# Wide fp32r scores in two half-height passes, and key and query splits placed by DMA, in a hybrid decoder step

## The chip, the cores and the metric

The kernel runs on one core of a Trainium2 chip. Its time is the device time in microseconds of one execution; a kernel's time is the median of its runs. The engines are TensorE (PE; its weight loads are listed as PEld), VectorE (DVE), ScalarE (ACT), GpSimd (POOL) and SyncE (SP), which issues most of the DMA transfers.

## What is computed

One layer of a hybrid trunk for a prompt of 1024 tokens and for 8 x 4 sample tokens: a projection of the normalised input, then a convolution group, a pooling group and an attention group with three branches, then the output projection, a SwiGLU block and two more normalisations. The stage that matters here is the attention of the prompt. Cut from the reference, for one tile of 128 queries:

```python
s = jnp.einsum('bqgrd,bngd->bgrqn', q, kc) * scale + tbl[...]     # compressed blocks
s = jnp.einsum('bqgrd,bgqmd->bgrqm', q, kg) * scale + bias        # selected blocks
s = jnp.einsum('bqgrd,bkgd->bgrqk', q, kw) * scale + tbl[...]     # window of 512
p = masked_softmax(s, mask)
o = jnp.einsum('bgrqk,bkgd->bqgrd', p, vw)                        # each branch with its own p and v
```

There are 8 heads of 64 channels in 2 key groups g of 4 heads r. With 1024 tokens every block is among the 16 selected ones, so the selected branch (br = 1) is causal attention over all keys up to the tile, and the window branch (br = 2) is a band of up to 640 keys.

## The kernel before

The prompt's attention goes over query tiles i = 0 to 7. In each, the groups of ORDER (line 129) follow one another: (g 0, br 1), (g 0, br 2), the compressed branch of both g, (g 1, br 1), (g 1, br 2). A group of br 1 or 2 has four jobs, one for each head; a job is 128 queries against w keys, with w = 128 (i + 1) for br 1 and at most 640 for br 2 (g_width, line 150). Jobs over 512 columns take two PSUM banks and are called wide here: 64 of them, all at i = 4 to 7. steps() (line 170) sets the order on all engines: a step gives one score job to TensorE and, three groups later (LAG), the tiles of an old group, each turned by four transposes (turn, line 845) and multiplied with the values (p_values, line 989).

Each engine works in order and waits on semaphores. For a job TensorE waits for its PSUM bank (exp_done), writes the scores (p_score, line 969), VectorE adds the bias and finds the maximum (p_biased_max, line 1775), ScalarE takes the exponential (p_exp, line 1364), VectorE scales by the reciprocal of the sum and the gate (weigh_head, line 1833), TensorE turns the probabilities and ScalarE copies them out of PSUM (line 1280).

Scores have nearly fp32 precision by splitting: a number is the sum of its fp32r rounding (high) and the rest (low). A head has only 64 channels, so the stationary tile qS holds the high part of a query in one half of the 128 rows and the low part in the other; kH holds the high part of the keys in both halves and kL the low part in both. Two full passes over the keys (lines 985 and 986) then give all four products. A wide job makes them on each half of its columns, four passes of w / 2.

POOL makes the splits while the attention runs: for each tile split_keys (line 2112) has four copies of 64 x 256 and four subtractions, split_queries (line 2127) for each g a copy and a subtraction of 64 x 512. It chains them one after the other, waits until TensorE no longer needs the tile's old contents, and signals k_split and q_split, on which TensorE waits at the first job of each (i, g).

Ahead of this stage stands the sample's attention (six jobs, lines 890 to 965), ahead of that the compression of keys (line 883: 64-row matmuls for the two g, in two PSUM banks) and kv_turn (line 813), which turns each token tile of keys and values by six transposes of 128 rows and one of 24. SP's queue, after the last cache pages (load_pages, line 607), waits at line 628 until all prompt scores are done and then loads what the output projection needs.

Of the kernel before, what the change touches and what calls it, by code (L numbers as in the profile page):

```python
# [14 lines left out]
F32 = mybir.dt.float32  # L15
F32R = mybir.dt.float32r
I32 = mybir.dt.int32
ALU = mybir.AluOpType
# [3 lines left out]
P = 128  # L22
D = 1024
T = 1024
NB, NS = 8, 4
TS = NB * NS
TT = T + TS
NT = T // P
# [3 lines left out]
CONV_W, POOL_W, NH, HD, KVH = 256, 256, 8, 64, 2  # L32
# [118 lines left out]
def g_width(n):  # L151
    i, _, br = GROUPS[n]
    return 8 * i + 7 if br == 0 else P * (i + 1) if br == 1 else P * min(i + 1, 5)


def g_tiles(n):

    return [0] if GROUPS[n][2] == 0 else list(range(0, g_width(n), P))
# [32 lines left out]
def score_places():  # L191

    places, last, at = [], [0] * 4, 0
    for k, (n, r) in enumerate(JOBS):
        wide = g_width(n) > 512
        at += at % 2 if wide else 0
        mine = [at % 4, at % 4 + 1] if wide else [at % 4]
        places.append((at % 4, max(last[b] for b in mine)))
        at += len(mine)
        for b in mine:  # L200
            last[b] = k + 1
    return places


PLACES = score_places()
ZTILES = [CONV_W, 0, CONV_W + P, P, OFF_POOL, OFF_POOL + P]
KINDS = [0, 1, 2, 4, 3, 5]
NU = len(ZTILES) + GQ + len(KINDS) + 1
# [75 lines left out]
def build(nc, A, out):  # L284
    ctx = ExitStack()
    with ctx:
# [3 lines left out]
        def at(name, shape, offset, dt=F32):  # L290
            return nc.alloc_sbuf_tensor_at(name, shape, dt, offset=offset)
# [67 lines left out]
        lastT = stin[0:32, :, :]  # L359


        kH = at("kH", [P, 2, KVH, T], M_L, F32R)
        kL = at("kL", [P, 2, KVH, T], M_L + 16384, F32R)
        pages = at("pages", [P, 8, NPG, 256], M_L)
        probTb = at("probTb", [P, NPT, 512], 158720)
        kcT = at("kcT", [P, KC_N - 1], 164864)
# [10 lines left out]
        WP = (64, T, 5 * P)  # L377
        wide = at("wide", [P, 2, GQ, WP[1]], 168960)
        narrow = at("narrow", [P, 2 * GQ * (WP[2] + WP[0])], 201728)
        qS = at("qS", [P, KVH, GQ, P], 224256, F32R)  # L380
        kcBD = at("kcBD", [P, P], 228352)
        small2 = at("small2", [P, 64], 228864)
        psums = [small2[:, 4 * k:4 * k + 4] for k in range(4)]
# [19 lines left out]
        def p_scores(n, r):  # L403

            b, w = PLACES[JOB[n, r]][0], g_width(n)
            if GROUPS[n][2] == 0:
                return bank[b]
            o = 512 * (b % 2) if w <= 512 else 512 - w // 2
            return scores[b // 2][:, o:o + w]

        def page_slot(pj, b):
# [32 lines left out]
            "const_in pack_in table_in table4_in gain_in x_in0 x_in1 x_in2 x_in3 x_in4 x_in5 x_in6 x_in7 x_in8 state_in z_in0 z_in1 z_in2 chan_in poolw_in "  # L444
            "tri_in table_mm table_ev stab_mm stab_ev fvec_ev fvec_out btab_in tsel_done prep "
            "sq_done ms_done rstd_done xn_done turn_x evac_xa evac_xd state_turn state_ev "
            "z_mm zH_done zL_done sig_done glu_done uq_ev kv_ev kvt_mm kvt_a kvt_d perm_done valid_done last_out "
            "dve pool pairsum pool_d conv_done mean_mm yc_done sq2_done var_mm std_done norm_done silu_in lin_done "
            "mix_done pool_mm newcols_done last_turn last_ev stores pzero "
            "late_zero turn_fill turn_drain page_in0 page_in1 page_in2 page_in3 cmpw_in0 cmpw_in1 cmpw_in2 cmpw_used cmp_half cmp_sum cmp_ev posr_in "  # L450
            "gate_mm gate_ev qbd_done score_mm score_in exp_done sum_read cmp_scaled turn_drain_d probT_used keys_used out_done rec_done scaled o_ev v_pad k_split q_split prob_zero "
            "x2_in0 x2_in1 x_pad mixH_done mixL_done raw_in0 raw_in1 wH_done wL_done unit_mm third_mm out_ev rest_ev "
            "acc_done moment_mm sd_done inv_done t_done silu_done up_scaled hid_done aH_done aL_done y_add gain2_in gain3_in "
            "lraw_in0 lraw_in1 lH_done lL_done last_mm y_last back_turn x_add sq_y accf_done ms3 rstd3 y_done_d y_done_a y_out").split()
# [59 lines left out]
        def _(sp):  # L514
# [110 lines left out]
            for pj in range(1, 4):  # L625
                load_pages(pj)

            sp.wait_ge(s["score_mm"], NSJ + NJ)

            def raw(w, par):  # L630

# [65 lines left out]
        def _(pe):  # L697
# [271 lines left out]
            def p_score(n, r):  # L969
                i, g, br = GROUPS[n]  # L970
                pe.wait_ge(s["exp_done"], NSJ + PLACES[JOB[n, r]][1])
                sc, w = p_scores(n, r), g_width(n)
                if br == 0:
                    for q in range(GQ):
                        mm = pe.matmul(sc[:, P * q:P * q + P], qT[:, q, P * i:P * i + P], kcBD[:, :], start=True, stop=True)
                else:
                    if br == 1 and r == 0:
                        pe.wait_ge(s["k_split"], i + 1)
                        pe.wait_ge(s["q_split"], 2 * i + g + 1)
                    k0 = 0 if br == 1 else P * (i + 1) - w  # L980
                    half_w = w if w <= 512 else w // 2
                    for c in range(0, w, half_w):
                        cols = slice(k0 + c, k0 + c + half_w)

                        pe.matmul(sc[:, c:c + half_w], qS[:, g, r, :], kH[:, br - 1, g, cols], start=True, stop=False)  # L985
                        mm = pe.matmul(sc[:, c:c + half_w], qS[:, g, r, :], kL[:, br - 1, g, cols], start=False, stop=True)
                mm.then_inc(s["score_mm"], 1)

            def p_values(n, x):
# [511 lines left out]
        def _(dve):  # L1501
# [187 lines left out]
            for kv, dst in ((0, ckT), (1, cvT)):  # L1689
# [3 lines left out]
                else:  # L1693
# [1 line left out]
                dve.tensor_copy(dst[:, :, NB * 32:NB * 32 + T // STRIDE], keysC[:, kv, 0:T].rearrange("p (n l) -> p l n", l=STRIDE)  # L1695
                                ).then_inc(s["perm_done"], 1)
            dve.wait_ge(s["kvt_d"], NT + 1)
            dve.tensor_scalar(kvtok[:, 0, KVC:KVC + NH], kvtok[:, 0, KVC:KVC + NH], cpk[:, C_VA:C_VA + 1], None, ALU.mult
                              ).then_inc(s["valid_done"], 1)

            for b_ in range(NB):
                key = ("cp", b_, 1)
# [72 lines left out]
            def p_biased_max(n, r):  # L1775
                i, g, br = GROUPS[n]
                w, h = g_width(n), GQ * g + r
                m = min(w, 256)
                job, sc = NSJ + JOB[n, r], p_scores(n, r)
                low = sc[:, w - m:w]  # L1780
                dve.wait_ge(s["score_mm"], job + 1)
                if br == 2 and i >= 4:
                    link(dve.tensor_tensor(sc[:, 0:P], sc[:, 0:P], tri[:, :], ALU.add))
                least = 3.0e38
                if w > m:
                    least = far[:, job % 2:job % 2 + 1]
                    link(dve.tensor_reduce(least, sc[:, 0:w - m], AX, ALU.min))
                dve.wait_ge(s["exp_done"], job - 3)
                dve.tensor_tensor_reduce(out=low, in0=low, in1=btab[:, h, 256 - m:], scale=1.0, scalar=least, op0=ALU.add,
                                         op1=ALU.min, accum_out=nmax[:, job % 4:job % 4 + 1]).then_inc(s["score_in"], 1)  # L1790
# [199 lines left out]
        def _(pool):  # L1990
# [109 lines left out]
                pool.memset(kvtok[:, 0:NT, c + HD:c + HD + P], 0.0).then_inc(s["v_pad"], 1)  # L2100
            pool.wait_ge(s["cmpw_used"], 4)
            pool.memset(pcmp, 0.0).then_inc(s["prob_zero"], 1)
            pool.wait_ge(s["probT_used"], PUNIT[("P", 2, 1)] + 1)
            count = [step[0]]

            def in_turn(op):

                count[0] += 1
                op.then_inc(s["pool"], 1)
                pool.wait_ge(s["pool"], count[0])  # L2110

            def split_keys(i):

                cols = slice(P * i, P * i + P)
                for g in range(KVH):
                    gp, other = slice(HD * g, HD * g + HD), slice(HD * (1 - g), HD * (1 - g) + HD)
                    in_turn(pool.tensor_copy(kH[gp, :, g, cols], keysT[gp, :, cols]))
                    in_turn(pool.tensor_copy(kH[other, :, g, cols], keysT[gp, :, cols]))
                for g in range(KVH):
                    gp, other = slice(HD * g, HD * g + HD), slice(HD * (1 - g), HD * (1 - g) + HD)  # L2120
                    for half in (gp, other):
                        op = pool.tensor_tensor(kL[half, :, g, cols], keysT[gp, :, cols], kH[gp, :, g, cols].bitcast(F32),
                                                ALU.subtract)
                        in_turn(op)
                pool.engine_nop().then_inc(s["k_split"], 1)

            def split_queries(i, g):

                gp, other = slice(HD * g, HD * g + HD), slice(HD * (1 - g), HD * (1 - g) + HD)
                q = qT[gp, :, P * i:P * i + P]  # L2130
                if i:
                    pool.wait_ge(s["score_mm"], NSJ + LASTJOB[GROUPS.index((i - 1, g, 2))] + 1)
                in_turn(pool.tensor_copy(qS[gp, g, :, :], q))
                in_turn(pool.tensor_tensor(qS[other, g, :, :], q, qS[gp, g, :, :].bitcast(F32), ALU.subtract))
                pool.engine_nop().then_inc(s["q_split"], 1)

            split_keys(0)
            split_queries(0, 0)
            split_queries(0, 1)
            for n, (i, g, br) in enumerate(GROUPS):  # L2140
                if g == 0 and br == 1 and i + 1 < NT:
                    pool.wait_ge(s["score_mm"], NSJ + LASTJOB[n] + 1)
                if (g, br) == (0, 1) and i + 1 < NT:
                    split_keys(i + 1)
                elif (g, br) == (0, 2):
                    if i + 1 < NT:
                        split_queries(i + 1, 0)
                elif (g, br) == (1, 2) and i + 1 < NT:
                    split_queries(i + 1, 1)
            pool.wait_ge(s["score_mm"], NSJ + NJ)  # L2150
            pool.memset(xs[0][:, NT, :], 0.0).then_inc(s["x_pad"], 1)
            pool.wait_ge(s["o_ev"], NT)
# [80 lines left out]
```

## Time and profile before

| | |
|---|---|
| median of 3 runs | 1519.06 us (1518.69 to 1521.65) |
| profiled execution: its time, its span | 1515.96 us, 1514.1 us |
| TensorE busy in the span | 1451.6 us (96%) |
| VectorE, ScalarE, GpSimd busy | 770.9, 478.1, 266.5 us |
| prompt's attention, first score to last values | about 343.8 to 600 us |
| mean granted TensorE clock | 0.986 |

The span is the profiled execution from its first to its last instruction; 1.9 us of its time lie outside. Times in the rows are microseconds from the span's start. An instruction on TensorE is listed from its start to a modelled end, and the next may start while it runs, so the distance between two starts says what a matmul costs in a row of them.

### The profile page before, as it was taken

The numbers are of one execution on the slowest core, as the hardware profiler recorded it, in microseconds if no ns is written. First come the engines' busy times: TensorE is split into PE (matmuls) and PEld (weight loads), VectorE is DVE, ScalarE is ACT, GpSimd is POOL, SyncE is SP. The second block draws the span as 40 slices with busy tenths as digits, with TensorE's granted clock in tenths as the row PEclk, the third lists the DMA queues.
The fourth block names the chain that finished last, engine by engine and source line by source line (L and its number), as shares of the span: only waits on it lengthen the run. The fifth ranks groups of instructions, "written<-read, shape, count | busy, mean of one in ns | idle before, by whom it ended". The sixth has DMA issues, their size and how long they took to land.

```text
span 1514.1 us, 22130 instructions
## 1 busy us (share of the span) xinstructions
PE 1451.6 (96%) x8743; PEld 1330.3 (88%) x8743; DVE 770.9 (51%) x1535; ACT 478.1 (32%) x961; POOL 266.5 (18%) x336
## 2 busy tenths in 40 slices
PE   6999999888999999899999999999999999999996
PEld 6999988556666666699999999999999999999996
DVE  5499933217988776322433343434253444435257
ACT  5122124235676666422221121111121112112123
POOL 2114102124322200034220000010101101010105
PEclk9999999998999999999999999999999999999998
DMA  8731115900000001133110202112020202112012
GB/s 204 192 78 30 44 31 142 311 9 1 1 1 1 1 1 43 30 85 98 56 43 19 68 26 63 49 35 77 11 74 15 74 21 64 35 53 62 23 49 115
DMA packets 147127, 88.49 MB, mean 58 GB/s; under 512 B 34370, under 2 KB 142873, under 8 KB 146945
## 3 DMA queue, kind: packets, MB, share of 16 engines
q1 hardware_dynamic: 144529, 78.22, 18.4%
q0 software_dynamic: 2496, 8.88, 2.2%
q8 instruction: 69, 1.13, 0.3%
q14 instruction: 33, 0.27, 0.1%
HBM read 78.33 MB, written 13.19 MB: 60 GB/s over the span
## 4 chain that ended last, share of the span: by engine, by line
PE 82%; DVE 8%; SPq 3%; DMA 3%; ACT 2%; issue 2%; POOL 0%; POOLq 0%; DVEq 0%; ACTq 0%
PE psA L1033 16%; PE psB L1033 16%; PE psC L1033 16%; PE psD L1005 7%; DVE ybuf L1621 4%; PE psC L700 4%; DMA zraw<-in_w_in 2%; PE psD L700 2%; PE psA L751 2%; PE psA L1062 2%; PE psC L1062 2%; PE psB L1062 2%; PE psB L751 2%; PE psC L751 2%; PE psB L985 1%
## 5 line engine op out<-in xcount | busy, mean ns | idle before, releaser
L2172 POOL TENSOR_TENSOR hid<-hid,rstdB 128x352 f32<-128x352 f32 x66 | 74.8, 1164 | 628.9 <-ACT hid L1458 628.9
L1397 ACT CAST wH<-wraw 128x1024 fp32r<-128x1024 f32 (+1 forms) x132 | 86.8, 658 | 259.8 <-PE psC L1033 176.3
L1005 PE MATMUL psD<-probTb,kvtok 128*128 128x512 f32 x264 | 135.0, 594 | 3.2 <-ACT featT L1389 3.1
L1853 DVE TENSOR_TENSOR wL<-wraw,wH 128x1024 fp32r<-128x1024 f32 (+1 forms) x132 | 107.3, 813 | 44.1 <-ACT wH L1397 44.1
L1033 PE MATMUL psB<-gH,wH 128*128 128x352 f32 x352 | 113.7, 323 | 0.0
L1033 PE MATMUL psA<-gH,wH 128*128 128x352 f32 x352 | 113.7, 323 | 0.0
L1033 PE MATMUL psC<-gH,wH 128*128 128x352 f32 x352 | 113.5, 322 | 0.0
L1033 PE MATMUL psA<-gH,wL 128*128 128x352 f32 x352 | 113.2, 322 | 0.0
L1033 PE MATMUL psA<-gL,wH 128*128 128x352 f32 x352 | 113.1, 321 | 0.0
L1033 PE MATMUL psB<-gH,wL 128*128 128x352 f32 x352 | 113.1, 321 | 0.0
L1033 PE MATMUL psB<-gL,wH 128*128 128x352 f32 x352 | 112.9, 321 | 0.0
L1033 PE MATMUL psC<-gL,wH 128*128 128x352 f32 x352 | 112.8, 321 | 0.0
L1033 PE MATMUL psC<-gH,wL 128*128 128x352 f32 x352 | 112.8, 320 | 0.0
L1621 DVE SCALAR_TENSOR_TENSOR ybuf<-glu,convw,ybuf 128x1296 f32<-128x1296 f32 x60 | 103.3, 1765 | 0.7
L1908 DVE TENSOR_TENSOR hid<-psA,rstdB 128x352 f32<-128x352 f32 x44 | 21.0, 520 | 161.2 <-PE psB L1033 161.2
L1916 DVE TENSOR_TENSOR hid<-psB,hid 128x352 f32<-128x352 f32 x22 | 11.5, 525 | 167.3 <-PE psC L1033 167.3
L1458 ACT ACTIVATE hid<-hid 128x352 f32<-128x352 f32 x66 | 29.9, 499 | 205.5 <-DVE hid L1908 205.5
L1280 ACT COPY probTb<-psC 128x512 f32<-128x512 f32 (+2 forms) x104 | 58.8, 566 | 46.0 <-PE psC L700 45.4
L1462 ACT CAST aH<-hid 128x352 fp32r<-128x352 f32 x66 | 31.5, 487 | 122.8 <-DVE hid L1916 121.8
L1033 PEld LDWEIGHTS psA<-gL,wH 128*128 128x128 f32 x352 | 66.4, 189 | 0.0
L1033 PEld LDWEIGHTS psA<-gH,wH 128*128 128x128 f32 x352 | 66.0, 188 | 0.2
L1033 PEld LDWEIGHTS psB<-gL,wH 128*128 128x128 f32 x352 | 66.2, 188 | 0.1
(427 smaller groups left out, 3958.2 us busy)
## 6 DMA issues: line engine op xcount, KB each, us to landing
wraw<-in_w_gu SPq DMA_DIRECT2D x44, 512.0 KB
wraw<-in_w_down SPq DMA_DIRECT2D x80, 128.0 KB
zraw<-in_w_in SPq DMA_DIRECT2D x12, 512.0 KB
xa<-in_x_prompt SPq DMA_DIRECT2D x8, 512.0 KB, 8.4
pages<-in_cache_cmp_kv SPq DMA_DIRECT2D x32, 128.0 KB, 2.3
xs<-in_x_prompt SPq DMA_DIRECT2D x8, 512.0 KB, 3.7
out_y_prompt<-xo SPq DMA_DIRECT2D x8, 512.0 KB, 3.6
out_new_win_sample<-in_cache_win_kv POOLq DMA_DIRECT2D x1, 4064.0 KB, 22.6
```

The lines of the kernel that those rows point to most:

```text
L700: return pe.transpose(dst, src, ident[0:n, 0:n])
L751: mm = pe.matmul(bank[3 * (m % 2) + n][:, 0:w], wt[:, m % 2, k, :], mv[:, k, c0:c0 + w], start=(k == 0 and wt is zH and mv is xH), stop=(k ...
L1005: mm = pe.matmul(o, kvtok[:, kt, vc:vc + P], pt, start=first, stop=((g, br) == ORDER[-1] and x == len(g_tiles(n)) - 1))
L1033: mm = pe.matmul(bank[3 * par + n][:, 0:cw], wt[:, par, k, :], mv[:, k, at:at + cw], start=(k == 0 and mv is mH and wt is wH), stop=(k == ...
L1062: mm = pe.matmul(b[:, 0:cw], wt[:, par, k, :], mv[:, k, c0:c0 + cw], start=False, stop=(k == KD - 1 and wt is wL))
L1280: op = sc_.copy(dst, srcfn(bank[turn_bank(u)]))
L1397: sc_.copy(wH[:, par, 0:nk, :], wraw[:, par, 0:nk, :]).then_inc(s["wH_done"], 1)
L1458: sc_.activation(hid[:, n, :], hid[:, n, :], ACT.Silu).then_inc(s["silu_done"], 1)
L1462: sc_.copy(aH[:, par, x // 2, at:at + cw], hid[:, n, :]).then_inc(s["aH_done"], 1)
L1621: op = dve.scalar_tensor_tensor(out=y, in0=x, scalar=w, in1=y, op0=ALU.mult, op1=ALU.add)
L1853: dve.tensor_tensor(wL[:, par, 0:nk, :], wraw[:, par, 0:nk, :], wH[:, par, 0:nk, :].bitcast(F32), ALU.subtract).then_inc(s["wL_done"], 1)
L2172: pool.tensor_tensor(hid[:, n, :], hid[:, n, :], rstdB[:, c0:c0 + cw], ALU.mult).then_inc(s["up_scaled"], 1)
```

## The change

Keys are split once, in two operations of POOL before the prompt's attention: the high part goes to keysH, and the low part takes the keys' own place (keysT). Queries are rounded to qH at once; their low part qL is made tile by tile, eight subtractions behind one wait. SP then copies within SBUF by DMA: load_keys builds kS, in which one half of the rows holds the high part of the keys and the other half the low part, with the halves exchanged from one block of 512 columns to the next; load_queries builds, for each of 16 units (i, g), a tile with qH in both halves and one with qL in both. Three such query slots exist; a load waits until the scores of the unit three before it are done. split_done, k_in, q_in0 to q_in2 replace k_split and q_split.

A job of up to 512 columns still has two full passes: qH against kS, qL against kS. A wide job is cut at the end of the block of 512 (low_width), and its scores are placed so that the cut falls on the border of the two PSUM banks. The first pass (qH) has all 128 rows on each part. The second (qL) uses only the 64 rows that hold the high part of the keys: rows 0 to 63 for the part in the one block, rows 64 to 127 for the part in the other, the shorter part first; the product of the two low parts is left out there. Both end on semaphores of their own (low_mm, score_mm), and VectorE waits for both.

```diff
+def low_width(n):
+
+    return 512 - (P * (GROUPS[n][0] + 1) - g_width(n))
@@ SP @@
+            def load_queries(u):
+                i, g = u // 2, u % 2
+                sp.wait_ge(s["split_done"], i + 2)
+                if u >= 3:
+                    last = (GROUPS.index(((u - 3) // 2, (u - 3) % 2, 2)), GQ - 1)
+                    sp.wait_ge(s["score_mm"], NSJ + JOB[last] + 1)
+                    if last in WIDE:
+                        sp.wait_ge(s["low_mm"], WIDE[last] + 1)
+                for k, q in enumerate((qH, qL)):
+                    for rows in range(0, P, HD):
+                        sp.dma_start(qS[u % 3][rows:rows + HD, k, :, :].bitcast(F32),
+                                     q[HD * g:HD * g + HD, :, P * i:P * i + P].bitcast(F32)).then_inc(s[f"q_in{u % 3}"], 16)
+            def load_keys(block):
+                cols = slice(512 * block, 512 * block + 512)
+                for k, half in enumerate((keysH, keysT)):
+                    row = HD * ((k + block) % 2)
+                    for g in range(KVH):
+                        for br in range(2):
+                            sp.dma_start(kS[row:row + HD, br, g, cols].bitcast(F32), ...).then_inc(s["k_in"], 16)
+            sp.wait_ge(s["split_done"], 1)
+            sp.wait_ge(s["probT_used"], PUNIT[("P", 1, 1)] + 1)
+            load_keys(0)
+            load_keys(1)
+            sp.wait_ge(s["k_in"], 256)
+            for u in range(2 * NT):
+                load_queries(u)
             sp.wait_ge(s["score_mm"], NSJ + NJ)
+            sp.wait_ge(s["low_mm"], len(WIDE))
@@ TensorE, p_score @@
-                        pe.wait_ge(s["k_split"], i + 1)
-                        pe.wait_ge(s["q_split"], 2 * i + g + 1)
-                    for c in range(0, w, half_w):
-                        cols = slice(k0 + c, k0 + c + half_w)
-                        pe.matmul(sc[:, c:c + half_w], qS[:, g, r, :], kH[:, br - 1, g, cols], start=True, stop=False)
-                        mm = pe.matmul(sc[:, c:c + half_w], qS[:, g, r, :], kL[:, br - 1, g, cols], start=False, stop=True)
+                        pe.wait_ge(s[f"q_in{u % 3}"], 64 * (u // 3 + 1))
+                        pe.wait_ge(s["k_in"], 256)
+                    hh, ll = qS[u % 3][:, 0, r, :], qS[u % 3][:, 1, r, :]
+                    k0 = P * (i + 1) - w
+                    keys = kS[:, br - 1, g, k0:k0 + w]
+                    if w <= 512:
+                        pe.matmul(sc, hh, keys, start=True, stop=False)
+                        mm = pe.matmul(sc, ll, keys, start=False, stop=True)
+                    else:
+                        low = low_width(n)
+                        parts = [(slice(0, low), slice(0, HD)), (slice(low, w), slice(HD, P))]
+                        for cols, _ in parts:
+                            pe.matmul(sc[:, cols], hh, keys[:, cols], start=True, stop=False)
+                        if 2 * low > w:
+                            parts.reverse()
+                        for cols, rows in parts:
+                            first = mm if cols is parts[1][0] else None
+                            mm = pe.matmul(sc[:, cols], ll[rows], keys[rows, cols], start=False, stop=True)
+                        first.then_inc(s["low_mm"], 1)
@@ VectorE, p_biased_max @@
                 dve.wait_ge(s["score_mm"], job + 1)
+                if (n, r) in WIDE:
+                    dve.wait_ge(s["low_mm"], WIDE[n, r] + 1)
@@ POOL, in place of split_keys, split_queries and their loop over the groups @@
+            in_turn(pool.tensor_copy(keysH[:, :, :], keysT[:, :, old]))
+            pool.tensor_tensor(keysT[:, :, old].bitcast(F32R), keysT[:, :, old], keysH[:, :, :].bitcast(F32), ALU.subtract
+                               ).then_inc(s["split_done"], 1)
+            in_turn(pool.tensor_copy(qH[:, :, old], qT[:, :, old]))
+            pool.wait_ge(s["probT_used"], PUNIT[("P", 2, 1)] + 1)
+            for i in range(NT):
+                cols = slice(P * i, P * i + P)
+                pool.tensor_tensor(qL[:, :, cols], qT[:, :, cols], qH[:, :, cols].bitcast(F32), ALU.subtract
+                                   ).then_inc(s["split_done"], 1)
```

## Rows read from the trace of the kernel before

**Rows 1.** Busy time by stretch: length, busy (instructions) of PE, PEld, DVE, ACT, POOL; PEclk, DMA.
```profile
343.80:396.00 52.20, 43.52 (x215) 32.85 (x216) 45.69 (x194) 33.73 (x114) 23.12 (x34) 0.87 0.00 1
396.00:437.80 41.80, 39.43 (x189) 26.86 (x189) 36.97 (x113) 30.20 (x71) 14.30 (x21) 1.00 0.01 1
437.80:476.70 38.90, 37.47 (x193) 26.56 (x193) 31.07 (x88) 26.27 (x54) 9.27 (x14) 1.00 0.00 1
518.10:563.10 45.00, 44.29 (x216) 30.25 (x216) 35.12 (x89) 29.90 (x58) 4.09 (x5) 1.00 0.00 1
```

**Rows 2.** Timeline of TensorE: start, length, engine, line, operation, operands, shapes.
```profile
552.92 0.40 PE L985 MATMUL psA<-kH,qS 128*128 128x512 f32 x1
553.15 0.40 PE L986 MATMUL psA<-kL,qS 128*128 128x512 f32 x1
...
559.27 0.31 PE L986 MATMUL psB<-kL,qS 128*128 128x320 f32 x1
...
559.71 0.60 PE L700 MATMUL psD<-cpk,wide 128*128 128x128 f32 x4
...
564.12 0.60 PE L700 MATMUL psC<-cpk,wide 128*128 128x128 f32 x4
564.56 1.02 PE L1005 MATMUL psD<-probTb,kvtok 128*128 128x512 f32 x2
565.42 0.60 PE L700 MATMUL psD<-cpk,wide 128*128 128x128 f32 x4
```

**Rows 3.** Timeline of TensorE, the compression of keys.
```profile
268.55 8.95 PE L883 MATMUL psA<-ckT,cmpw 64*128 64x322 f32 x64 [0.98 <-DVE cvT L1704]
```

**Rows 4.** Timeline of TensorE and its weight loads in kv_turn, around one 24-row transpose.
```profile
250.81 0.27 PE L700 MATMUL psD<-cpk,valsT 128*128 128x128 f32 x1
251.01 0.24 PE L700 MATMUL psD<-cpk,gatesT 24*128 24x24 f32 x1
251.18 0.44 PE L700 MATMUL psC<-cpk,keysC 128*128 128x128 f32 x2
251.45 0.27 PE L700 MATMUL psC<-cpk,keysT 128*128 128x128 f32 x1
...
251.01 0.13 PEld L700 LDWEIGHTS psD<-cpk,gatesT 24*128 24x128 f32 x1 [0.17 <-issue]
```

**Rows 5.** Timeline of TensorE, a score job after a wait for its bank.
```profile
386.12 0.44 PE L985 MATMUL psA<-kH,qS 128*128 128x384 f32 x1 [0.23 <-ACT narrow L1383]
386.40 0.34 PE L986 MATMUL psA<-kL,qS 128*128 128x384 f32 x1
```

**Rows 6.** Timelines of VectorE and POOL around one disturbed scaling.
```profile
385.12 1.27 POOL L2134 TENSOR_TENSOR qS<-qT,qS 64x512 fp32r<-64x512 f32 x1
385.23 1.39 DVE L1836 TENSOR_SCALAR wide<-wide,small 128x384 f32<-128x384 f32 x1
387.26 0.42 DVE L1836 TENSOR_SCALAR wide<-wide,small 128x384 f32<-128x384 f32 x1
```

**Rows 7.** The chain of waits, pieces of line 1836: start, length.
```profile
351.23 1.08 DVE wide L1836
...
366.65 0.95 DVE wide L1836
...
385.37 1.25 DVE wide L1836
```

**Rows 8.** The sample's attention by stretch, SP's issues, times to landing, TensorE, POOL.
```profile
287.00:343.70 56.70, 46.96 (x333) 28.60 (x329) 10.91 (x35) 19.72 (x47) 8.74 (x13) 0.91 0.27 82
...
287.67 7.47 SPq L617 DMA_DIRECT2D wide<-in_cache_slc_kv  x16
...
wide<-in_cache_slc_kv SPq DMA_DIRECT2D x16, 128.0 KB, 2.6
...
320.17 0.42 PE L943 MATMUL psD<-kvtok,probTb 32*32 32x128 f32 x8
...
335.73 0.60 POOL L2133 CAST qS<-qT 64x512 fp32r<-64x512 f32 x1
```

More of the change, by code:

```diff
@@ L205 @@
 PLACES = score_places()
+WIDE = {x: k for k, x in enumerate([x for x in JOBS if g_width(x[0]) > 512])}
 ZTILES = [CONV_W, 0, CONV_W + P, P, OFF_POOL, OFF_POOL + P]
@@ L359, in build @@
         lastT = stin[0:32, :, :]
-        kH = at("kH", [P, 2, KVH, T], M_L, F32R)
-        kL = at("kL", [P, 2, KVH, T], M_L + 16384, F32R)
+        kS = at("kS", [P, 2, KVH, T], M_L, F32R)
+        qH = at("qH", [P, GQ, TT], 20736 + 16 * TT, F32R)
+        qL = at("qL", [P, GQ, T], M_L + 16384, F32R)
+        keysH = at("keysH", [P, 2, T], 212224, F32R)
         pages = at("pages", [P, 8, NPG, 256], M_L)
@@ L379, in build @@
         narrow = at("narrow", [P, 2 * GQ * (WP[2] + WP[0])], 201728)
-        qS = at("qS", [P, KVH, GQ, P], 224256, F32R)
+        qS = [at(f"qS{k}", [P, 2, GQ, P], o, F32R) for k, o in enumerate((224256, M_K, M_K + 4 * TT))]
         kcBD = at("kcBD", [P, P], 228352)
@@ L407, in p_scores @@
                 return bank[b]
-            o = 512 * (b % 2) if w <= 512 else 512 - w // 2
+            o = 512 * (b % 2) if w <= 512 else 512 - low_width(n)
             return scores[b // 2][:, o:o + w]
@@ L446, in build @@
             "sq_done ms_done rstd_done xn_done turn_x evac_xa evac_xd state_turn state_ev "
-            "z_mm zH_done zL_done sig_done glu_done uq_ev kv_ev kvt_mm kvt_a kvt_d perm_done valid_done last_out "
+            "z_mm zH_done zL_done sig_done glu_done uq_ev kvt_mm kvt_a kvt_d perm_done last_out "
             "dve pool pairsum pool_d conv_done mean_mm yc_done sq2_done var_mm std_done norm_done silu_in lin_done "
@@ L450, in build @@
             "late_zero turn_fill turn_drain page_in0 page_in1 page_in2 page_in3 cmpw_in0 cmpw_in1 cmpw_in2 cmpw_used cmp_half cmp_sum cmp_ev posr_in "
-            "gate_mm gate_ev qbd_done score_mm score_in exp_done sum_read cmp_scaled turn_drain_d probT_used keys_used out_done rec_done scaled o_ev v_pad k_split q_split prob_zero "
+            "gate_mm gate_ev qbd_done score_mm score_in exp_done sum_read cmp_scaled turn_drain_d probT_used keys_used out_done rec_done scaled o_ev v_pad split_done k_in q_in0 q_in1 q_in2 low_mm prob_zero "
             "x2_in0 x2_in1 x_pad mixH_done mixL_done raw_in0 raw_in1 wH_done wL_done unit_mm third_mm out_ev rest_ev "
@@ L626, in _ @@
                 load_pages(pj)
+            def load_queries(u):
[16 more added lines that the diff above has]
+                        for br in range(2):
+                            sp.dma_start(kS[row:row + HD, br, g, cols].bitcast(F32),
+                                         (half[HD * g:HD * g + HD, br, cols] if k else half[HD * g:HD * g + HD, br, cols].bitcast(F32))).then_inc(s["k_in"], 16)
+            sp.wait_ge(s["split_done"], 1)
[5 more added lines that the diff above has]
+                load_queries(u)
             sp.wait_ge(s["score_mm"], NSJ + NJ)
+            sp.wait_ge(s["low_mm"], len(WIDE))
             def raw(w, par):
@@ L976, in p_score @@
                 else:
+                    u = 2 * i + g
                     if br == 1 and r == 0:
-                        pe.wait_ge(s["k_split"], i + 1)
-                        pe.wait_ge(s["q_split"], 2 * i + g + 1)
-                    k0 = 0 if br == 1 else P * (i + 1) - w
-                    half_w = w if w <= 512 else w // 2
-                    for c in range(0, w, half_w):
-                        cols = slice(k0 + c, k0 + c + half_w)
-                        pe.matmul(sc[:, c:c + half_w], qS[:, g, r, :], kH[:, br - 1, g, cols], start=True, stop=False)
-                        mm = pe.matmul(sc[:, c:c + half_w], qS[:, g, r, :], kL[:, br - 1, g, cols], start=False, stop=True)
+                        pe.wait_ge(s[f"q_in{u % 3}"], 64 * (u // 3 + 1))
[17 more added lines that the diff above has]
+                        first.then_inc(s["low_mm"], 1)
                 mm.then_inc(s["score_mm"], 1)
@@ L1697, in _ @@
             dve.wait_ge(s["kvt_d"], NT + 1)
-            dve.tensor_scalar(kvtok[:, 0, KVC:KVC + NH], kvtok[:, 0, KVC:KVC + NH], cpk[:, C_VA:C_VA + 1], None, ALU.mult
-                              ).then_inc(s["valid_done"], 1)
+            dve.tensor_scalar(kvtok[:, 0, KVC:KVC + NH], kvtok[:, 0, KVC:KVC + NH], cpk[:, C_VA:C_VA + 1], None, ALU.mult)
             for b_ in range(NB):
@@ L2102, in _ @@
             pool.memset(pcmp, 0.0).then_inc(s["prob_zero"], 1)
-            pool.wait_ge(s["probT_used"], PUNIT[("P", 2, 1)] + 1)
             count = [step[0]]
@@ L2110, in in_turn @@
                 pool.wait_ge(s["pool"], count[0])
-            def split_keys(i):
-                cols = slice(P * i, P * i + P)
[L2115 to L2149, printed above, removed]
+            old = slice(0, T)
```

## Prediction

> **What bounds the kernel now.** I read the busy time of the engines by stretch first, because the change touches one stage only, the prompt's attention [rows 1]. The stretches are cut where the compressed scores of a query tile (line 975) begin. The reader is to see two regimes. Up to 437.8 us TensorE is busy 43.52 of 52.20 and 39.43 of 41.80 us, so some 11 us are idle, while VectorE is busy 45.69 of the first 52.20. From 437.8 on TensorE is busy 37.47 of 38.90 and 44.29 of 45.00 us, and VectorE (35.12 of 45.00) and ScalarE have slack.
>
> A busy engine can still hide gaps, so I counted one stretch, 518.1 to 563.1. It holds 24 tiles to be turned and multiplied with the values. One of them, four transposes and two records of line 1005, takes 1.30 us (from 564.12 to 565.42) [rows 2]: 31.2 us. It holds 8 heads of 640 columns, 4 of 896 and 4 of 1024; by the pass times below that is 8 x 0.59 + 4 x 0.82 + 4 x 0.92 = 11.7 us. Without line 975 this makes 42.9 of 45.0 us. So there the passes of TensorE are the time, and what the change adds to or takes from TensorE for i of 4 and more, it adds to or takes from the span. All 64 wide jobs (scores of more than 512 columns: i = 4 to 7, two branches, eight heads) lie there.
>
> **The second pass, what it saves.** Starts of passes that stand back to back give the price of a pass [rows 2]: 0.23 us for 512 columns (552.92 to 553.15), 0.147 for 320 (three of them from 559.27 to 559.71). On the line through these two I estimate 0.205 for 448, 0.177 for 384, 0.12 for 256, 0.06 for 128. A wide job has four passes of half its width now: 0.59 us at 640, 0.71 at 768, 0.82 at 896, 0.92 at 1024. After the change it has two full passes, cut at the end of a 512-column block, and then two half-height passes that may run together and take as long as the longer one. That two half-height matmuls do run together shows in line 883 [rows 3]: 64 records of 322 columns take 8.95 us, 0.14 each. A record of 512 columns of the same plain fp32 takes 0.43 (line 1005, 0.86 for two), so 322 alone would take 0.27. The passes that remain:
> 640 cut 512/128 (24 jobs: both branches at i = 4, the window at i = 7): 0.23 + 0.08 + 0.23 = 0.54, saves 0.05. The 128-column pass is bounded by 0.06 (the line) and 0.11 (a transpose of 128 columns in a row of them [rows 4], where a load has only a short pass to hide under); I take 0.08, since here a 512-column pass covers the load.
> 640 cut 384/256 (16 jobs): 0.18 + 0.12 + 0.18 = 0.48, saves 0.11. 768 (8 jobs): 0.23 + 0.12 + 0.23 = 0.58, saves 0.13. 896 (8): 0.64, saves 0.18. 1024 (8): 0.69, saves 0.23.
> Together 24 x 0.05 + 16 x 0.11 + 8 x 0.54 = 7.3 us saved, if changing the height of the array were free.
>
> **What changing the height costs.** The trace has a clean case before the attention: in kv_turn six 128-row transposes are followed by one of 24 rows and then by 128-row ones again [rows 4]. Transposes in a row start 0.11 apart (four take 0.44 from 564.12 to 564.56 [rows 2]). After the last one, at 250.81, the 24-row one starts at 251.01, 0.20 later, and its weight load begins only then, after 0.17 us of "issue" and no releaser. So 0.09 us are lost, and the load is not taken ahead. The way back: the next pair starts at 251.18 and the one after it at 251.45, 0.27 for two instead of 0.22, which is a weight load that nothing hides. The round trip from 250.81 to 251.45 takes 0.64 for what would be 0.44: 0.20 lost. kv_turn has seven such round trips, alike to 0.01 us.
> In a wide job the trip goes from a full fp32r pass to a half-height fp32r pass and back to transposes. I price it in four steps: 0.09 to let the full pass run out; 0.10 for the first half-height weight load with no cover (an fp32r pass after a stall starts its successor 0.28 later, 386.12 to 386.40, against 0.18 in a row [rows 5]); 0.09 before the transposes; 0.05 for their first load. That is 0.33 us. The lower bound is the 0.20 of kv_turn; the upper is 0.43, if the two halves' weights load one after the other at 0.10 each. I take 0.33, since the first load is of the very form that the 0.28 row shows, and line 883 shows two halves loaded without loss.
> 64 x 0.33 = 21.1 us against 7.3: 13.8 us more on TensorE (5.5 to 20.2 by the bounds). Per job: +0.28 at 640 cut 512/128, +0.22 cut 384/256, +0.20 at 768, +0.15 at 896, +0.10 at 1024. In the stretches that hold the first wide jobs, TensorE is idle 2.4 and 1.4 us; I let this absorb 1.5. That leaves +12.3.
>
> **The splits that leave the attention.** POOL's copies and subtractions (lines 2117 to 2134) are busy 37 us between 343.8 and 437.8 [rows 1] (23.12 and 14.30). TensorE does not wait for them, but VectorE is slowed: the scaling of 384 columns (line 1836) takes 0.42 us at 387.26 and 1.39 at 385.23, beside a POOL subtraction of 1.27 at 385.12 [rows 6]. In the chain of waits three such pieces stand with 1.08, 0.95 and 1.25 us [rows 7]; at their undisturbed length (0.2 to 0.4) they would give back some 2.2 us, with small ones about 2.5. The bounds are 0 (VectorE's time is given back to another wait) and 6 (half of the 11 us for which TensorE idles). I take -2.5. For i of 4 and more it is worth nothing, as VectorE has slack.
>
> **What is put in their place.** POOL splits all keys and rounds all queries once. By 512 elements a copy takes 0.60 us [rows 8] and a subtraction 1.27 [rows 6]: 2048 of each for the keys and 4096 copied for the queries are 2.4 + 5.1 + 4.8 us, before and during the sample's attention, in which VectorE is busy 10.91 of 56.70 us; I cost it at 0, at most 1. The eight query subtractions, 1.3 us each, follow the values of job 2, where the first tile's splits stand now (a query copy at 335.73).
> SP's queue gets 16 key transfers behind the wait for job 1's last values (line 943 at 320.17) [rows 8]. At 0.47 us an issue (7.47 for 16) and 2.6 to land [rows 8] they are in by 331. The first queries need POOL's first subtraction, which can start no later than that copy at 335.73 and most likely at some 331, and four transfers (1.9 + 2.6): in by 337 to 341.5, before the first scores at 343.8 [rows 1]. Later queries are placed three units ahead; a unit's four transfers take 4.5 us, two units some 20 on the mean of the first 94 us (nine units) [rows 1] and more afterwards. Cost 0. Without that cover it would be up to 4.5 us for each of 16 units, and what is queued behind them on SP (the loads after the last score) would start later too. The new wait of VectorE for the first of the two half-height passes ends with or before the one for the second: 0.
>
> **The rivals.** (1) Changing the height costs nothing between these fp32r forms, for example because the half-height weights load while the full pass still streams and the array need not run empty. For it: line 883 keeps two row groups busy at once. Against it: no change of height in kv_turn is free. It gives -7.3 - 2.5 = -9.8: 1509.3. It decides as soon as a trip costs under 0.11 us, the 7.3 shared among 64.
> The Trainium skill, "TensorE: Matmul & The Clock Gate", Part 3 (The mechanism), leads to this rival: weight loads for row groups that do not conflict are pulled ahead of running matmuls, and packed matmuls start about 4 ns apart; by that the time is 1509.3. The rows of kv_turn don't agree with it for a change of height, as the load waits 0.09 us there. "TensorEngine Tiling (Array Packing)", Key Properties, speaks against the change: it says that a new tiling mode drains the engine; it gives no price.
> (2) Only the array's running out is paid and the first load is hidden: 0.23 a trip, 64 x 0.10 = 6.4 less: +3.4, 1522.5. Against it the late load at 251.01.
> (3) The change does not do what it says, the two half-height passes run one after the other. Then the shorter comes on top: 24 x 0.08 + 16 x 0.12 + 8 x (0.12 + 0.18 + 0.23) = 8.1: 1537.0. Against it line 883, which however is plain fp32.
>
> **How the numbers follow.** +12.3 - 2.5 = +9.8. Against the profiled execution (1515.96 in all) this gives 1525.8; the median of the runs, 1519.06, is 3.1 above that execution, so I predict 1529.0 (1528.9 rounded). Chances: this forecast 0.62, with a range of its own of 1522 to 1536; rival 1 0.18; rival 2 0.10; rival 3 0.07; something unseen, such as late queries, 0.03. The range 1513 to 1538 leaves out most of rival 1 and what lies above rival 3. 0.2% (3 us) is about what a measurement can tell from no change: faster 0.19, same 0.10 (half of rival 2, a little of the forecast), slower 0.71.
>
> **What would show it.** Per wide job: at 1024 columns the time from its first pass to the next transposes, 1.02 us if right, 0.69 by rival 1. The start of the first half-height pass against the start of the short full pass before it, and the weight load between them: early by rival 1, late by 0.09 if right. The stretches of i = 5 to 7 longer by some 0.2 us a job, those up to 396 shorter by 2 to 3 us, with line 1836 at 0.42 for 384 columns throughout. TensorE waiting for a query transfer would make the prediction wrong upwards; unbroken starts across the change of height, or VectorE's relief worth more than 6 us, downwards.

## The result and the profile after

| | before | after |
|---|---|---|
| median of 7 runs each, side by side | 1518.88 us (1516.20 to 1521.65) | 1527.56 us (1523.87 to 1530.13) |
| after : before | | 1.0060 (95%: 1.0048 to 1.0072) |
| profiled execution: its time, its span | 1515.96, 1514.1 us | 1527.65, 1525.5 us |

The change makes the kernel slower by 9.1 us by the ratio (7.3 to 10.9), by 8.7 by the medians. The forecast was +9.8, 1529.0 us.

Engines over the whole span, page of the kernel after: busy time, share of the span, instructions.

```profile
PE 1469.1 (96%) x8743; PEld 1323.0 (87%) x8743; DVE 760.6 (50%) x1535; ACT 479.9 (31%) x961; POOL 220.3 (14%) x251
```

TensorE is busy 17.5 us more than before, VectorE 10.3 and POOL 46 us less: work left two engines, and the busiest got more. Where this falls shows in the busy time by stretch (columns as in [rows 1]), cut where the compressed scores of tiles i = 0, 3, 4, 5, 6 and 7 begin. First after:

```profile
348.34:404.70 56.36, 51.89 (x250) 38.49 (x250) 45.46 (x213) 39.42 (x124) 0.00 (x0) 0.89 0.23 57
404.70:436.23 31.53, 30.45 (x144) 19.10 (x142) 25.53 (x85) 22.40 (x52) 0.00 (x0) 1.00 0.14 34
436.23:478.10 41.87, 41.21 (x192) 24.02 (x193) 30.54 (x88) 26.62 (x54) 0.00 (x0) 1.00 0.10 26
478.10:522.70 44.60, 43.94 (x205) 25.58 (x204) 32.72 (x88) 28.66 (x56) 0.00 (x0) 1.00 0.10 25
522.70:570.60 47.90, 47.24 (x218) 27.15 (x217) 34.66 (x88) 30.74 (x58) 0.00 (x0) 1.00 0.05 12
```

The same tiles before, as far as [rows 1] have no stretch with these borders:

```profile
346.05:406.50 60.45, 51.81 (x249) 37.76 (x250) 53.33 (x213) 39.49 (x124) 25.98 (x38) 0.90 0.00 1
406.50:437.80 31.30, 28.93 (x144) 19.94 (x142) 27.92 (x86) 22.59 (x52) 10.65 (x16) 1.00 0.00 1
476.70:518.10 41.40, 40.67 (x205) 28.61 (x205) 33.45 (x89) 28.44 (x56) 8.53 (x13) 1.00 0.01 1
```

Tiles 0 to 2, without a wide job, take 56.36 instead of 60.45 us: TensorE has the same 52 us of work, VectorE 7.9 us less. Every later one is longer: 41.87 against 38.90 us at i = 4, 44.60 against 41.40, 47.90 against 45.00. At i = 5 and 6 that is what TensorE is busier (3.3 and 3.0); at i = 4 it is busier by 3.7, of which 0.8 went into its idle time. TensorE now idles 0.66 us in each of the last three. (The first stretch starts 2.3 us later than before; more on that below.)

The cause in single jobs: timeline of TensorE after (start, length, engine, line, operation, operands, shapes, records), two heads of 1024 columns at i = 7. Lines 1031 and 1036 are the full first passes and the half-height second passes, 740 the transposes, 1047 and 1056 the values.

```profile
558.29 1.02 PE L1047 MATMUL psD<-probTb,vctok 128*128 128x512 f32 x2
558.75 1.03 PE L1031 MATMUL psA<-kS,qS 128*128 128x512 f32 x2
559.72 0.50 PE L1036 MATMUL psA<-kS,qS 64*128 64x512 f32 x2
560.15 0.66 PE L740 MATMUL psD<-cpk,narrow 128*128 128x128 f32 x4
560.64 1.02 PE L1056 MATMUL psD<-probTb,kvtok 128*128 128x512 f32 x2
561.10 1.03 PE L1031 MATMUL psB<-kS,qS 128*128 128x512 f32 x2
562.06 0.51 PE L1036 MATMUL psB<-kS,qS 64*128 64x512 f32 x2
562.50 0.66 PE L740 MATMUL psC<-cpk,narrow 128*128 128x128 f32 x4
```

The weight loads of the first of these jobs:

```profile
559.15 0.19 PEld L1031 LDWEIGHTS psA<-kS,qS 128*128 128x128 f32 x1 [0.24 <-issue]
559.71 0.19 PEld L1036 LDWEIGHTS psA<-kS,qS 64*128 64x128 f32 x2 [0.37 <-issue]
560.15 0.42 PEld L740 LDWEIGHTS psD<-cpk,narrow 128*128 128x128 f32 x4 [0.25 <-issue]
```

And the same two heads before:

```profile
552.05 0.80 PE L985 MATMUL psA<-kH,qS 128*128 128x512 f32 x1
552.69 0.40 PE L986 MATMUL psA<-kL,qS 128*128 128x512 f32 x1
...
553.39 0.60 PE L700 MATMUL psD<-cpk,narrow 128*128 128x128 f32 x4
553.83 1.02 PE L1005 MATMUL psD<-probTb,kvtok 128*128 128x512 f32 x2
554.29 0.79 PE L985 MATMUL psB<-kH,qS 128*128 128x512 f32 x1
...
555.62 0.60 PE L700 MATMUL psC<-cpk,narrow 128*128 128x128 f32 x4
```

From transposes to transposes a head takes 2.35 us (560.15 to 562.50) instead of 2.23 (553.39 to 555.62): three passes' worth take 0.12 more than four. The two half-height passes do run together, 0.50 us for two; the records that this row groups start 4 ns apart (559.715 and 559.719). But the weights of the pair load only at 559.71, after 0.37 us in which the loader stood idle on "issue", and those of the transposes only at 560.15. Before, the weights of a full pass load while the pass ahead of it runs (timeline of the weight loads before; the pass ahead starts at 552.92, the pass itself at 553.15 [rows 2]):

```profile
552.92 0.19 PEld L986 LDWEIGHTS psA<-kL,qS 128*128 128x128 f32 x1
```

### The profile page after: what moved, and what is told of

Read it like the earlier page. It is cut to its first block, busy times and chain, and to the rows that moved or that the text cites. A ratio compares the mean times of both kernels' runs of the same rounds, so it can differ in the third digit from the quotient of the medians.

```text
span 1525.5 us, 22181 instructions
## 1 busy us (share of the span) xinstructions
PE 1469.1 (96%) x8743; PEld 1323.0 (87%) x8743; DVE 760.6 (50%) x1535; ACT 479.9 (31%) x961; POOL 220.3 (14%) x251
## 4 chain that ended last, share of the span: by engine, by line
PE 83%; DVE 7%; SPq 3%; DMA 3%; ACT 2%; issue 1%; POOL 0%; POOLq 0%; DVEq 0%; ACTq 0%
PE psA L1084 16%; PE psB L1084 16%; PE psC L1084 16%; PE psD L1056 7%; PE psC L740 4%; DVE ybuf L1672 4%; PE psD L740 2%; PE psA L1113 2%; DMA zraw<-in_w_in 2%; PE psA L791 2%; PE psC L1113 2%; PE psB L1113 2%; PE psB L791 2%; PE psC L791 2%; PE psA L1036 1%
## 5 line engine op out<-in xcount | busy, mean ns | idle before, releaser
L1084 PEld LDWEIGHTS psB<-gH,wL 128*128 128x128 f32 x352 | 66.2, 188 | 0.0
```

The source lines that it names most:

```text
L1084: mm = pe.matmul(bank[3 * par + n][:, 0:cw], wt[:, par, k, :], mv[:, k, at:at + cw], start=(k == 0 and mv is mH and wt is wH), stop=(k == ...
```

## The experiments

Theory: a trip to half height and back costs TensorE 0.33 us in each wide job, more than the pass that the pair saves; and POOL's splits, once they have left the attention, give VectorE's time back. Rivals: the height is free and something else is late; the pair runs one pass after the other; what was put in place of the splits costs something.

**Height taken out, old cut.** The second pass of the kernel after at full height, in equal halves as before:

```diff
-                        low = low_width(n)
-                        parts = [(slice(0, low), slice(0, HD)), (slice(low, w), slice(HD, P))]
-                        for cols, _ in parts:
+                        for c in range(0, w, w // 2):
+                            cols = slice(c, c + w // 2)
                             pe.matmul(sc[:, cols], hh, keys[:, cols], start=True, stop=False)
...
-                            mm = pe.matmul(sc[:, cols], ll[rows], keys[rows, cols], start=False, stop=True)
+                            mm = pe.matmul(sc[:, cols], ll, keys[:, cols], start=False, stop=True)
```

> The changed kernel, but the second pass of a wide job keeps all 128 rows and the halves are equal again, as before; keys and queries are still split once and placed by DMA. Height theory (each change of array height costs some 0.33 us a job): the 64 trips go, and only the relief of VectorE is left, 2.5 to 4 us below the kernel before: 1515 to 1516.5. Rival, the placing by DMA and its waits cost the time: no faster than the changed kernel, about 1527.

Measured: 1514.54 us, 0.9982 of before (0.9972 to 0.9993), 2.7 us faster than before and 11.8 below after (by the difference of the ratios; 9.4 to 14.3). Its stretches at i = 4 and 5:

```profile
435.08:473.50 38.42, 37.47 (x193) 26.52 (x193) 30.00 (x88) 26.25 (x54) 0.00 (x0) 1.00 0.11 28
473.50:515.00 41.50, 40.77 (x205) 28.73 (x205) 32.47 (x89) 28.53 (x56) 0.00 (x0) 1.00 0.11 26
```

TensorE is busy 37.47 and 40.77 us, as before (37.47 and 40.67), against 41.21 and 43.94 after. So all that the late stretches lose comes with the second pass, not with the new tiles, their DMA copies or the waits on them.

**Height taken out, new cut.** One line of the kernel after:

```diff
-                            mm = pe.matmul(sc[:, cols], ll[rows], keys[rows, cols], start=False, stop=True)
+                            mm = pe.matmul(sc[:, cols], ll, keys[:, cols], start=False, stop=True)
```

> The changed kernel with one edit: the second pass keeps all 128 rows; the cut at the block of 512 stays. Height theory: as the run with equal halves, plus 0.03 to 0.09 us for each of the 24 jobs cut 512/128, so 0.7 to 2.2 us above it: about 1516 to 1518.5. Rival, the short passes of the cut cost the time: within 2 us of the changed kernel, about 1527.

Measured: 1513.35 us, 0.9973 of before (0.9963 to 0.9984): below both kernels, 4.1 us under before, 13.2 under after (10.8 to 15.6). It makes four full passes at the cut of the change, so the cut and the order cost nothing that these runs tell apart, and the half height alone costs the 13.2, pass saved included. For the short passes of the cut I had expected 0.7 to 2.2 us more than with equal halves, and that did not show: this run is 1.2 us below that one by the medians, and their intervals overlap. Its 1024-column job:

```profile
548.81 1.03 PE L1031 MATMUL psA<-kS,qS 128*128 128x512 f32 x2
549.68 0.63 PE L1036 MATMUL psA<-kS,qS 128*128 128x512 f32 x2
550.15 0.60 PE L740 MATMUL psD<-cpk,narrow 128*128 128x128 f32 x4
```

From first pass to transposes it takes 1.34 us with four passes, where after takes 1.40 with three.

**The height alone, in the kernel before.** In the wide jobs both first passes, then both second passes on one and the same 64 rows (the products of the other 64 are left out there):

```diff
+                    gp = slice(HD * g, HD * g + HD) if w > 512 else slice(0, P)
...
-                        mm = pe.matmul(sc[:, c:c + half_w], qS[:, g, r, :], kL[:, br - 1, g, cols], start=False, stop=True)
+                    for at_, cols in halves:
+                        mm = pe.matmul(sc[:, at_], qS[gp, g, r, :], kL[gp, br - 1, g, cols], start=False, stop=True)
```

> The kernel before with one edit: in the 64 wide jobs both first passes come first and the two second passes use only the 64 rows that hold the high part of the query, for both halves of the columns the same rows, so that they can't run together (the product of the two low parts is left out there). Nothing is saved, the trip is added. Height theory: 64 x 0.33 = 21 us above the kernel before, 1540 (1532 at the lower bound of 0.20 a trip, 1546 at 0.43). Rival, height costs nothing: 1519.

Measured: 1535.51 us, 1.0124 of before (1.0097 to 1.0151), +18.8 us (14.7 to 22.9), 0.29 for each of 64 trips. No pass is saved here, and besides the height only the order of the four passes differs. At i = 5 and 6, where TensorE has no slack, the stretches grow by 5.17 and 5.07 us for 16 jobs: 0.32 each.

**The pair kept from running together.** In the kernel after both half-height passes use rows 0 to 63 (in the second part these hold the low part of the keys):

```diff
-                            mm = pe.matmul(sc[:, cols], ll[rows], keys[rows, cols], start=False, stop=True)
+                            mm = pe.matmul(sc[:, cols], ll[0:HD], keys[0:HD, cols], start=False, stop=True)
```

> The changed kernel with one edit: both half-height passes of a wide job use rows 0 to 63, so that they can't run together. The trip stays. (For the part of the other block this multiplies the low part of the query with the low part of the keys; the product of low query and high keys is left out there.) If the pair runs together in the changed kernel, the shorter pass now comes on top, 8.1 us over all: about 1535.7. Rival, the pair never ran together: no difference, about 1527.5.

Measured: 1533.81 us, 1.0107 of before (1.0075 to 1.0139), 7.1 us over after (1.9 to 12.3, the two intervals taken together). The pair at 1024 columns:

```profile
562.20 1.03 PE L1031 MATMUL psA<-kS,qS 128*128 128x512 f32 x2
563.16 0.72 PE L1036 MATMUL psA<-kS,qS 64*128 64x512 f32 x2
563.81 0.66 PE L740 MATMUL psD<-cpk,narrow 128*128 128x128 f32 x4
```

0.72 us for two instead of 0.50, and 0.65 instead of 0.43 to the transposes: one pass of 0.22 comes on top. So in the change the pair does run together, and rival 3 is out.

**A second trip.** In the kernel after each part has its full pass and then its half-height pass, so a wide job goes down and up twice:

```diff
-                        for cols, _ in parts:
-                            pe.matmul(sc[:, cols], hh, keys[:, cols], start=True, stop=False)
-                        if 2 * low > w:
-                            parts.reverse()
                         for cols, rows in parts:
...
+                            pe.matmul(sc[:, cols], hh, keys[:, cols], start=True, stop=False)
                             mm = pe.matmul(sc[:, cols], ll[rows], keys[rows, cols], start=False, stop=True)
```

> The changed kernel with the four passes of a wide job in another order: full and half height on the first part, then full and half height on the second. The passes are the same; there are two trips a job instead of one, and the two half-height passes can't run together. Height theory: 64 x 0.33 to 0.38 us for the second trip and 8.1 us for the lost pairing, 29 to 32 us above the changed kernel: 1557 to 1560. Rival, only the pairing matters and height is free: 1535.7. Rival, neither matters: 1527.5.

Measured: 1557.51 us, 1.0262 of before (1.0231 to 1.0294), 30.7 us over after (25.5 to 35.8). 8.1 of it are passes that no longer run together (the estimate of rival 3; 7.1 in the run above), so the second trip costs 22.6 to 23.6, 0.35 to 0.37 for each of 64. The end of a 1024-column job:

```profile
583.51 0.49 PE L1033 MATMUL psB<-kS,qS 64*128 64x512 f32 x1
583.93 0.50 PE L1032 MATMUL psB<-kS,qS 128*128 128x512 f32 x1
584.36 0.50 PE L1033 MATMUL psB<-kS,qS 64*128 64x512 f32 x1
584.79 0.65 PE L740 MATMUL psC<-cpk,narrow 128*128 128x128 f32 x4
```

Starts are 0.42 to 0.43 apart, where passes of one height stand 0.23 apart [rows 2]: each change of height, up or down, costs 0.20.

**POOL's work put back.** The first experiment's kernel, in which POOL also makes the copies and subtractions of the kernel before, at the same places, into a tile that nobody reads:

```diff
+        junk = at("junk", [P, 4, P], 164864, F32R)
...
+                in_turn(pool.tensor_copy(junk[gp, :, :], q))
+                in_turn(pool.tensor_tensor(junk[gp, :, :], q, junk[gp, :, :].bitcast(F32), ALU.subtract))
```

> The run with equal halves and full height, with POOL given back the copies and subtractions of the kernel before, at the same points and of the same shapes, into a scratch tile that nobody reads. If what was gained in the first four tiles is VectorE no longer being slowed by POOL: 2.5 to 4 us above the run without them, at the time of the kernel before, about 1519. Rival, the gain comes from another place (waits, queries placed earlier): same time as the run without them.

Measured: 1520.07 us, 1.0016 of before (1.0003 to 1.0028); 5.2 us over the same kernel without that work by the ratios (5.5 by the medians), more than expected. VectorE's eight scalings of 384 columns in the selected branch, at i = 2 (its probabilities lie in the tile named wide; group, busy us and mean ns; first before, then this kernel, then after):

```profile
L1836 DVE TENSOR_SCALAR wide<-wide,small 128x384 f32<-128x384 f32 x8 | 5.4, 671 | 0.1
```

```profile
L1885 DVE TENSOR_SCALAR wide<-wide,small 128x384 f32<-128x384 f32 x8 | 4.2, 524 | 0.1
```

```profile
L1888 DVE TENSOR_SCALAR wide<-wide,small 128x384 f32<-128x384 f32 x8 | 3.3, 417 | 0.1
```

With POOL idle the mean is the undisturbed 0.42 of [rows 6]; with it the mean rises, although nobody waits for POOL. All 64 scalings of up to 512 columns, of both branches, take 34.1 us before, 32.8 here and 24.6 after, so most of the delay comes back. In this run's profile the granted clock also stands at 0.50 from 370 to 376 us, where before, after and the first experiment have 1.00. So its single stretches are not compared here, and how much of the 5.2 us passes through the clock is not shown.

## Why the prediction was right, step by step

**The bound** held. One reading of it was off: 343.80 and 396.00 in [rows 1] are not where compressed scores begin (those of tiles 0 and 3 begin at 346.05 and 406.50), but with the right borders TensorE idles 11.0 us before 437.8 just as well (8.6 and 2.4). After minus the first experiment, cut at the compressed scores of i = 4, 5, 6 and 7, is what the second pass does to each stretch (from i = 3 on; us):

| stretch from the scores of tile i | 3 | 4 | 5 | 6 | 7 to the last values | sum |
|---|---|---|---|---|---|---|
| sum of the forecast's prices per job | 1.7 | 4.0 | 3.2 | 2.9 | 2.1 | 13.8 |
| measured | 1.27 | 3.45 | 3.14 | 2.86 | 2.44 | 13.2 |

(The jobs stand in these stretches as they do in the trace of before, some of a tile's in the next stretch.) What TensorE got, the span got, down to a few hundredths in the two stretches at i = 5 and 6. In the first two, where TensorE idled, 1.0 us was absorbed; I had let 1.5 go. By the runs the same difference is 11.8 (against equal halves) and 13.2 (against the same cut); the forecast was 12.3.

**What the second pass saves** held: the pair costs one pass (0.72 became 0.50), and undoing that costs 7.1 us where I had 8.1.

**The price of the trip** was 0.33 in four steps. In the single records of the first 1024-column job after, the second full pass starts at 559.390 and the pair 0.325 later, where full passes follow after 0.233: 0.09 for the run-out, as assumed. The transposes start 0.431 after the pair, 0.20 more than a pass: 0.09 for the run-out and 0.10 to 0.11 for the pair's first load, which starts at 559.714, with the pair itself. The values start 0.49 after the transposes instead of 0.44: 0.05 for their first load. The sum is 0.345. The four steps came from a 24-row transpose [rows 4] and a job after a stall [rows 5], in other forms, and hold for these fp32r passes; the upper bound, two loads one after the other, did not happen.
The time from the first pass to the next transposes, 1.02 us if right, is 1.40 in the rows. The first pass is listed 0.42 early, while the values before it still stream: 1.34 stands before, for four passes of 0.23. That leaves 0.98, and 0.05 falls behind the transposes' start, where my 1.02 had wrongly counted it in. The loads speak against rival 1, which I had drawn from the Trainium skill, "TensorE: Matmul & The Clock Gate", Part 3 (The mechanism). Matmuls packed on different rows do start 4 ns apart, as it says. But it has weights pulled ahead only for row groups that don't conflict, or into a background weight buffer. The full pass holds all rows, so its first case did not bear on the pair's load, and by the load at 559.71 the second did not help across this change of height. "TensorEngine Tiling (Array Packing)", Key Properties, has the drain at a mode switch; here it is 0.09 us each way, and the first load that it leaves bare costs as much again.

**The relief of VectorE, -2.5, was the mis-sized term.** From the compressed scores of i = 0 to those of i = 5 the first experiment is 5.6 us shorter than before (by tile 1.3, 1.2, 1.5, 1.0 and 0.5); POOL's work put back costs 5.2. After itself is 4.1 shorter in the tiles 0 to 2, where I had 2 to 3 for the stretches up to 396. I had named the mechanism and its upper bound of 6, but sized it by the three pieces that stand in the chain of waits [rows 7]. The scalings between 343 and 440 us, grouped by shape, would have told more. The 64 of up to 512 columns take 34.1 us before and 24.6 after; two of the eight groups, the widest and the narrowest of the selected branch, before and then after:

```profile
L1836 DVE TENSOR_SCALAR wide<-wide,small 128x512 f32<-128x512 f32 x8 | 5.4, 673 | 0.1
...
L1836 DVE TENSOR_SCALAR wide<-wide,small 128x128 f32<-128x128 f32 x8 | 5.3, 658 | 0.1
```

```profile
L1888 DVE TENSOR_SCALAR wide<-wide,small 128x512 f32<-128x512 f32 x8 | 3.9, 484 | 0.1
...
L1888 DVE TENSOR_SCALAR wide<-wide,small 128x128 f32<-128x128 f32 x8 | 2.3, 284 | 0.1
```

So 9.5 us of VectorE were POOL's doing, and over half of them lay on the path. "For i of 4 and more it is worth nothing" was nearly right: 0.5 us at i = 4, nothing later. In [rows 6] the disturbed scaling begins 0.11 us after the subtraction and ends at 386.62, 0.23 after it. The Trainium skill, "SBUF — State Buffer", Who interferes with whom, says that these two engines share a pair of ports, that a tensor_scalar of VectorE can need the pair (in its two-port modes), and that whoever issues first holds it for the whole instruction while the other blocks. The row agrees in that the subtraction came first and the scaling ended only behind it, though 0.23 us behind and not its whole 0.42; which mode VectorE was in no row shows.

**What was put in place, 0, was too little.** With POOL's old work back and full height, all that differs from before is the new placing, with POOL's splits ahead of the attention (and the old copies going nowhere): 2.4 us slower than before (0.5 to 4.3). No transfer was late, as I had argued. SP issued the keys and the first queries by 338.0, the first scores start at 346.07 and TensorE waits for none of them, though an issue took 0.63 us instead of 0.47 (timeline of SP after):

```profile
322.50 2.46 SPq L657 DMA_DIRECT2D kS<-keysH  x4
...
331.04 2.52 SPq L657 DMA_DIRECT2D kS<-keysT  x4
335.34 1.28 SPq L647 DMA_DIRECT2D qS<-qH  x2
336.66 1.30 SPq L647 DMA_DIRECT2D qS<-qL  x2
```

POOL's three large steps took 1.9, 4.5 and 3.6 us where I had 2.4, 5.1 and 4.8. What the profile after shows of a cost is that the attention begins 2.3 us later. About 0.5 is a wait for VectorE in the sample's attention that grew from 2.2 to 2.7, beside the first of POOL's eight subtractions; it is 2.7 in all six profiles with the new placing and 2.2 in both without (waits of TensorE after, 287 to 349 us; the last number is the longest):

```profile
PE psC L740 <- DVE narrow L1815: 4.0, 2, 2.7
```

About 1.5 lies in kv_turn, ahead of all that was changed. TensorE waits 1.63 us for ScalarE there in both kernels; after that wait the granted clock falls in this execution, from 252 to 254 us to 0.50, the lower of its levels (1.2 GHz), and before it stays at 1.00 (the stretch after, then before):

```profile
252.00:254.00 2.00, 2.00 (x10) 1.62 (x9) 0.45 (x1) 0.59 (x1) 1.25 (x5) 0.50 0.89 222
```

```profile
252.00:254.00 2.00, 2.00 (x16) 1.60 (x15) 0.90 (x2) 1.17 (x2) 1.23 (x5) 1.00 0.87 256
```

The profile of the two-trip kernel, which holds the change too, has 1.00 there, and its attention begins only 0.4 us later than before; over the six profiles with the new placing that delay runs from 0.4 to 2.4 us, so the 2.3 is no measure of the change. Such a low stretch stands there in five of the six profiles with the new placing and in neither of the two without it, too few to say whether the change makes it likelier. So 0.5 us of the 2.4 is seen in its place; the rest stays open.

**The sum.** Forecast: 12.3 - 2.5 + 0 = +9.8. By the runs, from before over POOL put back and the first experiment to after: +2.4 for the placing, -5.2 for POOL, +11.8 for the second pass, +9.0. The two wrong terms err by 2.4 and 2.7 in opposite ways, so it was luck that the total came out nearer than its parts. Rival 2 (first load hidden) fell with the load at 559.71.

## What to carry to other kernels

Half the rows of the array are no half price: count the changes of height, 0.20 us each between fp32r passes and 0.14 into transposes here, against the passes saved, and change height once for many passes rather than once in every job. Look for the worth of moving POOL's elementwise work by grouping every VectorE instruction of a stretch by shape and comparing its mean with the undisturbed one, not by the pieces in the chain alone. A change of two parts is worth taking apart: here the split and placement with full-height passes is 4.1 us faster than before (0.9973), and the other part costs 13.2.

## What the runs showed of the hardware

A pair of fp32r matmuls on the two halves of the rows starts 4 ns apart and streams as one (0.50 us against 0.72 on one half). A change of height, in either direction, costs 0.20 us between 512-column passes: 0.09 before the next load begins, and a load that nothing covers. A whole trip costs about the same in each order that ran: 0.345 in the change, 0.32 where the half-height passes share their rows, 0.35 to 0.37 for a second one. Behind the same wait of 1.63 us TensorE's granted clock fell in some executions and not in others.
